# The sample sequences' attention moved among the query heads of the dense tiles, the gate one-hots split otherwise between VectorE and ScalarE, and the dense stage's first loads moved ahead

## The chip, the cores and the metric

The kernel runs on one core of one Trainium2 chip. The metric is the device time of one launch in microseconds. Most executions of one program agree within 0.3%. Profile times are counted from the first instruction of the one profiled execution, on the engines PE (TensorE), DVE (VectorE), ACT (ScalarE), POOL (GpSimd) and SP (SyncE, which only issues transfers here).

## The reference, cut to what matters

One layer of a streaming encoder, everything in f32, on 640 tokens: a prompt of 512 (four tiles of 128 rows) and eight sample sequences of 16 new frames, each with 256 cached frames (one more tile of 128 rows).

```
z = rmsnorm(x) @ w_in                      # FoX q,k,v,forget; MLA latents
prompt:  FoX (8 heads, causal, forget bias) and MLA (8 heads, block-causal) over 512 keys
samples: the same for 16 queries over 256 cached + 16 new keys, 8 sequences
x += concat(FoX out, MLA out) @ w_o
h = rmsnorm(x)
q = rmsnorm(h @ w_pq)                      # 8 PEER heads, two halves of 128
s1, s2 = q halves @ sub_keys               # 128 first and 128 second keys
top 16 of each half, top 16 of their sums -> 16 experts of 128*128, gates = softmax
out = sum over a token's 128 experts: gate * gelu(u_e . h) * v_e
y = rmsnorm(x + out)
```

## The kernel before, in words

Each engine has one hand-written instruction stream; semaphores are the only order between them. The five tiles are in two groups, `TILES = [(0, 1, 2), (3, 4)]`. The **dense tiles** 0 to 2 (group 0) get their PEER output from full matrix products over all 16,384 experts with a gate matrix that is zero almost everywhere. The **gathered tiles** 3 and 4 (group 1; tile 4 holds the samples) fetch their experts' rows by index with indirect DMAs.

1. **Projections** (0 to 208 us). `h @ w_in` in three f32r passes a product (high by high, high by low, low by high). The FoX query projection is transposed and cut by columns into 256 and 384 (`copy_projection`, L699 to L703; `pe`, L939 to L942).
2. **Attention of tiles 0 to 2.** `PLAN` (L62) lists steps `(kind, head pair c, query tile i)`, `FIRST` = 24 of them. A step has scores, row maximum (DVE), exponentials (ACT), normalising (DVE), transposes (PE), a copy (ACT) and `values` (PE), spread over three rounds of the loop.
3. **Output projection and norm of tiles 0 to 2** (`project_out`, `norm`, `transpose_h2`).
4. **Group 0's PEER queries**, eight heads: `queries` (32 passes on PE), `copy_queries` (ACT), `key_scores` (PE), `copy_scores` (ACT), then on DVE `half_choices` (top 16 of each half) for each head and `pair_choices` for each two heads. POOL turns the chosen positions into expert numbers (`decode`, L577), 16 to 20 us a pair.
5. **The other attention**: 4 MLA steps of tile 3, then for each `c` a FoX step of tile 3 and two sample steps. Once the choices are known (`turn_choices` transposes them, ACT copies them into `gT`, `i1T`, `i2T`), 13 of the 48 **gate turns** run among these steps.
6. **`later()`** (L369): the output projections and norms of tiles 3 and 4, group 1's queries and choices, and the other 35 gate turns, in one order that DVE, ACT and PE share.
7. **The dense stage**, 128 blocks of 128 experts (L1232 to L1248): 24 passes of 384 columns (`hh`, `hl` by `uh`, `ul`) and 18 of 512 columns (`values_block`); beside it DVE, ACT and POOL do the gathered tiles, 2 experts for each token a block.

A gate turn is 8 tokens (`PART`). For each token `bsel` is the one-hot row of its 128 second keys, and `asel` the one-hot row of its 128 first keys times the gates; PE multiplies them (`sum_gates`) into the token's 128 by 128 gate matrix, ACT copies it from PSUM into `stage` (`evict`), and each 4 turns a 2 MB store takes `stage` to DRAM. Of the eight `asel`, DVE makes six already scaled, and two plain in one instruction, which ACT scales (`scale_two`). `bsel` and `asel` have two buffers:

```
if k >= 2:
    dve.wait_ge(sel_used, 2 * k - 2)
```

The dense stage is opened by DVE (L1593 to L1599), after the last choices, the expert numbers `eidx` and four clears. SP loads the first `peer_u` block, then waits for all of `eidx`, and only inside the loop issues the next `ub`, the first `vb` and the gates `gbuf`; POOL gathers all its first rows after `eidx`.

Of the kernel before, what the change touches and what calls it, by code (L numbers as in the profile page):

```python
# [7 lines left out]
F32 = mybir.dt.float32  # L8
# [3 lines left out]
ALU = mybir.AluOpType  # L12
# [40 lines left out]

# [7 lines left out]
PLAN = [(kind, c, i) for kind in ("mla", "fox") for c in range(4) for i in (2, 0, 1)]  # L62
FIRST = len(PLAN)
PLAN += [("mla", c, 3) for c in range(4)]
FOX_AGAIN = len(PLAN)
for c in range(4):
    PLAN += [("fox", c, 3), ("sample", 2 * c, 0), ("sample", 2 * c + 1, 0)]
ALL = len(PLAN)
FOX_START = PLAN.index(("fox", 0, 2))
GATES_FROM = FOX_AGAIN + 2  # L70
IN_SLOTS = ALL + 3 - GATES_FROM
IN_STEP = 20
QUERY_ORDER = [("queries", 0), ("scores", 0), ("queries", 1), ("scores", 1)] + [
    (step, h + n) for h in range(2, PH, 2) for step in ("queries", "scores") for n in range(2)]
# [4 lines left out]
    "eps_col": 16512, "ident": 16544, "stat": 17056, "dgw": 17120, "ones": 17120, "small": 17632, "cb": 17888,  # L79
    "gfin": 17888, "fk": 18688, "x2X": 18688, "vbuf3": 21984, "yout": 21984, "gkv": 28928, "bfb": 29440,  # L80
    "gq": 29600, "pB": 30624, "hh": 30976, "kT": 30976, "qbd": 41216, "x2Y": 43264, "qrs": 45312, "gm": 49312,
    "zS": 49408, "ga": 51456, "keysY": 51456, "selb": 51456, "vb3": 54528, "gffn": 55552, "w_ukT": 55552,
    "eidx": 58624, "hl": 59648, "lfs": 59648, "selh": 60736, "pC": 62784, "qps": 62784, "prob": 66880,
    "h2Y": 71936, "nc3": 79168, "pq2Y": 80128, "uh0": 80128, "w_oY1": 80128, "fv": 80192, "scbY": 84224,
    "uh1": 84224, "fq": 90432, "iota": 90432, "acth": 90944, "idxX": 90944, "selT": 90944, "ub0": 94016,
# [8 lines left out]
    "krl": 181920, "ckvn": 184480, "c_rrow": 187040, "pA": 187680, "zT": 187680, "choX": 189824,  # L94
    "idxY": 189824, "ub2": 189824, "w_oX3": 189824, "candY": 192704, "qmS": 195872, "latT": 196288,
    "wpqX1": 196288, "actl": 197056, "pqY": 197056, "oTX": 198016, "ncT": 199968, "gbuf": 200128,
    "ckTs": 200384, "w_oY2": 200384, "nc_mid": 202016, "vn": 202560, "pq2X": 204480, "kTs": 206656,
    "h_hi0": 208160, "w_oY0": 208576, "w_oX1": 210304, "candX": 215360, "w_oY3": 216768, "h_hi1": 218400,
    "ckr": 221888, "pqX": 221888, "krTs": 223936, "ub3": 224704,
}  # L100

def peer_step_kernel(nc, t_in, t_out):

# [3 lines left out]
    with ExitStack() as ctx:  # L108
# [220 lines left out]
        def outs_before(n):  # L329

            if n >= FIRST:
                return 8 + n - FIRST - 1
# [1415 lines left out]
```

## Time and profile before

| | |
|---|---|
| median of 3 runs | 2002.46 us (2001.95 to 2002.55) |
| the profiled execution's own time | 2003.78 us |
| its span, first to last instruction | 2002.0 us |
| PE busy | 1811.4 us (90%) |
| DVE busy | 1584.2 us (79%) |
| ACT busy | 772.1 us (39%) |
| POOL busy | 952.5 us (48%) |
| chain that ended last, by engine | PE 80%, DVE 13%, DMA 2%, ACT 2%, POOL 1%, issue 1% |
| dense stage, steady part | 923 to 1985 us |

The span is cut into 40 equal slices; a digit is the busy share in tenths, 9 is 90% or more:

```profile
PE   6999998965999977536999999999999999999998
DVE  5305532997553688985999999999999999999999
ACT  4321621122443454413434443444344434443443
PEclk8999999987878998867999999999999999999999
```

The right part of the row is the dense stage, in which PE is always busy. Left of it PE and DVE take turns in being full. A busy PE is modelled: each pass is drawn with its drain, so the distance from one start to the next tells more than a pass's length.

### The profile page before, as it was taken

Reading aid. Unit: us, or ns where it says so; the run is one execution under the profiler, and the core shown is the slowest. Engines: PE = TensorE matmul, PEld = TensorE weight load, DVE = VectorE, ACT = ScalarE, POOL = GpSimd, SP = SyncE. Lnnn points to the kernel's source line nnn. Section 1 sums busy time; section 2 is a strip of 40 time slices with the busy share of each in tenths; the row PEclk is TensorE's granted clock in tenths of the full one; section 3 lists DMA queues with packets and bytes.
Section 4 is the critical chain, followed back from the end, with each engine's and each line's share of the span. In section 5 each row is a group of like instructions: output and inputs, shape, how many; then the busy total and the mean of one; then the engine's idle time right before and its main releaser. Section 6 shows DMA issues by size and latency. Waiting matters only on the chain.

```text
span 2002.0 us, 28007 instructions
## 1 busy us (share of the span) xinstructions
PE 1811.4 (90%) x9103; PEld 1499.5 (75%) x9103; DVE 1584.2 (79%) x3299; ACT 772.1 (39%) x1277; POOL 952.5 (48%) x779
## 2 busy tenths in 40 slices
PE   6999998965999977536999999999999999999998
PEld 4882645643786766425999999999999999999997
DVE  5305532997553688985999999999999999999999
ACT  4321621122443454413434443444344434443443
POOL 0003000363000011255777777777777777767772
PEclk8999999987878998867999999999999999999999
DMA  6110302210324432239999999999999999999994
GB/s 241 43 62 2 127 23 85 84 56 28 128 96 168 168 148 106 84 123 365 405 386 409 405 395 393 401 404 394 399 400 406 388 404 397 404 393 400 400 405 190
DMA packets 161626, 516.26 MB, mean 258 GB/s; under 512 B 18048, under 2 KB 51776, under 8 KB 155808
## 3 DMA queue, kind: packets, MB, share of 16 engines
q0 software_dynamic: 73728, 268.47, 34.0%
q1 hardware_dynamic: 86112, 221.89, 29.6%
q10 hardware_dynamic: 1728, 25.17, 3.1%
q8 instruction: 32, 0.52, 0.1%
q14 instruction: 26, 0.21, 0.0%
HBM read 484.62 MB, written 30.84 MB: 257 GB/s over the span
## 4 chain that ended last, share of the span: by engine, by line
PE 80%; DVE 13%; DMA 2%; ACT 2%; POOL 1%; issue 1%; SPq 0%; DVEq 0%; ACTq 0%; POOLq 0%
PE ps L1225 26%; PE ps L1241 9%; PE ps L1242 9%; PE ps L1243 9%; PE ps L1118 4%; PE ps L1093 4%; PE ps L1162 3%; PE ps L943 2%; PE ps L945 2%; PE ps L944 2%; PE ps L1074 1%; DVE bsel L1509 1%; PE ps L1050 1%; DVE asel L1516 1%; DMA vb<-in_peer_v 1%
## 5 line engine op out<-in xcount | busy, mean ns | idle before, releaser
L627 POOL DMA_INDIRECT ubuf<-in_peer_u,ix x256 | 382.6, 1494 | 156.2 <-POOL ix L652 109.1
L627 POOL DMA_INDIRECT vbuf<-in_peer_v,ix x256 | 395.1, 1543 | 78.0 <-issue 78.0
L1241 PE MATMUL ps<-hh,uh 128*128 128x384 f32 x1024 | 348.9, 341 | 38.8 <-DVE ul L1265 19.8
L1242 PE MATMUL ps<-hl,uh 128*128 128x384 f32 x1024 | 346.4, 338 | 0.0
L1243 PE MATMUL ps<-hh,ul 128*128 128x384 f32 x1024 | 345.1, 337 | 0.0
L1611 DVE SCALAR_TENSOR_TENSOR ubuf<-ubuf,h2Y 128x1024 f32<-128x1024 f32 x256 | 302.8, 1221 | 5.3 <-DMA ubuf<-in_peer_u,ix 5.3
L1225 PE MATMUL ps<-vh,acth 128*128 128x512 f32 x774 | 242.9, 395 | 0.0
L1225 PE MATMUL ps<-vh,actl 128*128 128x512 f32 x774 | 242.0, 394 | 0.0
L1225 PE MATMUL ps<-vl,acth 128*128 128x512 f32 x774 | 241.7, 393 | 0.0
L889 ACT ACTIVATE vh<-vb 128x1024 fp32r<-128x1024 f32 x128 | 135.9, 1062 | 255.3 <-PE ps L1225 255.1
L1241 PEld LDWEIGHTS ps<-hh,uh 128*128 128x128 f32 x1024 | 193.5, 189 | 45.6 <-DVE ul L1265 20.3
L1242 PEld LDWEIGHTS ps<-hl,uh 128*128 128x128 f32 x1024 | 193.6, 189 | 5.2
L1243 PEld LDWEIGHTS ps<-hh,ul 128*128 128x128 f32 x1024 | 193.3, 189 | 0.0
L1265 DVE TENSOR_TENSOR vl<-vb,vh 128x1024 fp32r<-128x1024 f32 x128 | 156.5, 1223 | 25.6 <-ACT vh L889 25.5
L1225 PEld LDWEIGHTS ps<-vl,acth 128*128 128x128 f32 x774 | 145.5, 188 | 34.6
L1225 PEld LDWEIGHTS ps<-vh,actl 128*128 128x128 f32 x774 | 145.3, 188 | 33.5
L1162 PE MATMUL ps<-asel,bsel 128*128 128x128 f32 x768 | 114.0, 311 | 58.9 <-DVE asel L1516 41.3
L1635 DVE SCALAR_TENSOR_TENSOR x2Y<-vbuf,wts,x2Y 128x1024 f32 x128 | 163.8, 1280 | 0.0
L1631 DVE SCALAR_TENSOR_TENSOR x2Y<-vbuf,wts,x2Y 128x1024 f32 x128 | 163.8, 1280 | 0.0
L1225 PEld LDWEIGHTS ps<-vh,acth 128*128 128x128 f32 x774 | 143.4, 188 | 23.0
L1265 DVE TENSOR_TENSOR ul<-ub,uh 128x1024 fp32r<-128x1024 f32 x129 | 157.5, 1221 | 0.0
L1162 PEld LDWEIGHTS ps<-asel,bsel 128*128 128x128 f32 x768 | 107.8, 223 | 64.8 <-issue 64.4
(351 smaller groups left out, 2828.0 us busy)
## 6 DMA issues: line engine op xcount, KB each, us to landing
ub<-in_peer_uT SPq DMA_DIRECT2D x129, 512.0 KB, 6.8
vb<-in_peer_v SPq DMA_DIRECT2D x128, 512.0 KB, 6.9
gate_matrix<-stage ACTq DMA_DIRECT2D x12, 2048.0 KB, 7.0
gbuf<-gate_matrix SPq DMA_DIRECT2D x64, 384.0 KB, 11.6
wpqX<-in_wpq SPq DMA_DIRECT2D x8, 1024.0 KB, 5.0
wpqY<-in_wpq SPq DMA_DIRECT2D x8, 1024.0 KB, 5.1
w_oX<-in_w_o SPq DMA_DIRECT2D x4, 1024.0 KB, 7.9
kTs<-in_past_k SPq DMA_DIRECT2D x8, 512.0 KB, 4.0
```

The costliest lines, as they stand in the source:

```text
L627: nc.gpsimd.indirect_dma_start(out=dst[slot][:, e, :], out_offset=None, in_=t_in[table], in_offset=bass.IndirectOffsetOnAxis(ix[:, slot, e ...
L889: A(vh[:, s % 2], vb[s][:], ACT.Copy).then_inc(vh_ready, 1)
L1093: last = mm(ps[:, 2 * (t % 2) + j], GR[g].oT[:, c, at * P:(at + 1) * P], GR[g].w_o[c // 2][:, c % 2, j * 512:(j + 1) * 512], start=(c == 0 ...
L1162: last = mm(ps[:, 6 + half, j * P:(j + 1) * P], bsel[:, k % 2, tok], asel[:, k % 2, tok], start=True, stop=True)
L1225: ins = mm(ps[:, 2 * d + half], a[:, d * P:(d + 1) * P], v[:, half * 512:(half + 1) * 512], start=False, stop=last_block and n == 2, skip_ ...
L1241: mm(ps[:, 6 + slot, 0:NTD], uh[slot][:, k], hh[:, k], start=(k == 0), stop=False)
L1242: mm(ps[:, 6 + slot, 0:NTD], uh[slot][:, k], hl[:, k], start=False, stop=False)
L1243: last = mm(ps[:, 6 + slot, 0:NTD], ul[s][:, k], hh[:, k], start=False, stop=(k == KD - 1))
L1265: V.tensor_tensor(low, full, high.bitcast(F32), ALU.subtract).then_inc(done, 1)
L1611: ins = V.scalar_tensor_tensor(out=ubuf[s][:, e], in0=ubuf[s][:, e], scalar=1.0, in1=row(h2Y), op0=ALU.mult, op1=ALU.mult, accum_out=dots[ ...
L1631: V.scalar_tensor_tensor(out=row(x2s), in0=vbuf[s][:, 0], scalar=wts[:, s, 0:1], in1=row(x2s), op0=ALU.mult, op1=ALU.add).then_inc(half_do ...
L1635: V.scalar_tensor_tensor(out=row(x2s), in0=vbuf[s][:, 1], scalar=wts[:, s, 1:2], in1=row(x2s), op0=ALU.mult, op1=ALU.add).then_inc(acc_don ...
```

## The change: what it does

- **Attention.** `PLAN` now takes all four prompt tiles in one loop, in the order 3, 0, 2, 1 (32 steps), and then the eight samples. The FoX query projection is cut into 512 and 128 columns (`fqS`).
- **Samples among heads.** Each of group 0's eight heads is now followed, on every engine, by a part of a sample: PE does queries, sample scores, the transposes of the sample before, key scores, the values of the sample before. Sample h uses the banks 4 to 7; its outputs lie in columns 384 to 511 of banks 6 and 7, beside its transposes, so the next transposes wait until DVE has copied them out. Group 0's queries and scores have one buffer in place of two.
- **Output projections of tiles 3 and 4**, their norms and `turn_choices` follow before `later()`.
- **All 48 gate turns are in `later()`.** DVE makes four of eight `asel` scaled and four plain in one instruction (`SCALED`), which ACT scales. The ring of `bsel` and `asel` has four buffers (`RING`).
- **The dense stage's first loads.** The store's layout is `[P, 16, CHUNKS, 256]`, so that a load of gates is one run of 3 KB in a partition (1 KB before) and a store has runs of 1 KB (16 KB before). Before the loop SP loads `ub` 0 and 1, `vb` 0 and the first gates as soon as the gate matrix is stored; in the loop it is one block further ahead. `eidx` comes in two parts: with the first, POOL gathers `ubuf` 0 and 1 early.
- Keys are loaded once (`keysT`), and the SBUF map is laid out anew.

```
-PLAN = [(kind, c, i) for kind in ("mla", "fox") for c in range(4) for i in (2, 0, 1)]
+PLAN = [(kind, c, i) for kind in ("mla", "fox") for c in range(4) for i in (3, 0, 2, 1)]
 FIRST = len(PLAN)
+PLAN += [("sample", b, 0) for b in range(DB)]
...
+            turn = 0
+            behind = {("start", 0): 2, ("normed", 3): 1, ("normed", 4): 2, ("queries", 0): 2, ("scores", 0): 1,
+                      ("queries", 1): 2, ("scores", 1): 1}
...
-                behind[stages[-1]] = 4
+                behind[stages[-1]] = 6
...
@@ SP @@
+            for h in range(2, PH):
+                sp.wait_ge(pq_done, h - 1)
+                load_query_weights(0, h)
+                load_keys(h)
+                if h > 2:
+                    load_values(h - 1)
...
             load_u(slice(0, 1), 0)
             for k in range(2):
                 sp.wait_ge(g_stored[k], 8 * CHUNKS)
+            load_u(slice(1, 2), 1)
+            load_v(slice(0, P), 0)
+            for q in range(4):
+                load_gates(slice(0, 1), slice(0, 1), q)
             sp.wait_ge(x2_folded, 2 * TD)
-            sp.wait_ge(eidx_ready, 1)
+            sp.wait_ge(eidx_ready, 2)
...
@@ POOL @@
+                if pair == 1:
+                    pool.wait_ge(eidx_ready, 1)
...
+                    gather_rows(ubuf, "peer_u", range(2), u_loaded)
@@ ACT @@
+            for h in range(PH):
+                copy_queries(0, h)
+                if h >= 1:
+                    copy_transposed(FIRST + h - 1)
+                copy_scores(0, h)
+                exponentials(FIRST + h)
...
-                for j in range(PART - 2, PART):
+                for j in range(PART - SCALED, PART):
...
@@ PE @@
+                if n > FIRST:
+                    pe.wait_ge(o_copied, PAIRS + n - FIRST)
...
+            for h in range(PH):
+                queries(0, h)
+                scores(FIRST + h)
+                if h >= 1:
+                    transpose_probabilities(FIRST + h - 1)
+                key_scores(0, h)
+                if h >= 1:
+                    sample_values(h - 1)
+            project_out(TD)
+            transpose_probabilities(ALL - 1)
+            sample_values(DB - 1)
...
+            project_out(TD + 1)
+            turn_choices()
@@ DVE @@
-                if k >= 2:
-                    dve.wait_ge(sel_used, 2 * k - 2)
+                if k >= RING:
+                    dve.wait_ge(sel_used, 2 * (k - RING) + 2)
...
+            row_max(FIRST)
+            normalise(FIRST)
+            for h in range(1, PH + 1):
+                items = half_choices(0, h - 1)
+                some(items, 8)
+                if h >= 2:
+                    copy_out(FIRST + h - 2)
+                some(items, 12)
+                if h < PH:
+                    row_max(FIRST + h)
+                some(items, 4)
+                if h < PH:
+                    normalise(FIRST + h)
...
+                if h % 2 == 0:
+                    finish(pair_choices(0, h // 2 - 1))
+            dve.sem_inc(gap_ready, 1)
+            gate_values(0)
+            norm(TD)
+            norm(TD + 1)
+            low_part(hl[:], GR[0].h2T[:], hh[:], hh_ready, 1, hl_ready)
...
+                    if x == 1:
+                        indices(slice(0, 2 * TK)).then_inc(eidx_ready, 1)
```

## Rows read from the trace of the kernel before

**Rows 1.** Busy time by stage: stretch, length, each engine's busy us, then PEclk, DMA, GB/s.
```profile
317.00:427.00 110.00, 106.44 (x449) 70.98 (x450) 81.22 (x466) 20.60 (x38) 31.61 (x24) 0.99 0.22 77
500.00:615.00 115.00, 114.81 (x686) 91.74 (x687) 61.41 (x178) 50.25 (x105) 3.22 (x12) 0.77 0.34 118
664.00:880.00 216.00, 148.18 (x900) 132.31 (x900) 187.09 (x692) 100.12 (x163) 37.03 (x37) 0.87 0.31 120
923.30:1985.00 1061.70, 1061.70 (x5315) 961.98 (x5316) 1021.37 (x1397) 447.53 (x665) 799.24 (x620) 1.00 1.00 392
```
**Rows 2.** Timeline of PE at the FoX query projection: start us, length us, what [idle before].
```profile
113.92 0.39 PE L945 MATMUL ps<-wv_hi,h_lo 128*128 128x512 f32 x1
114.15 0.28 PE L943 MATMUL ps<-h_hi,wq_hi 128*128 128x256 f32 x1
...
121.16 0.28 PE L943 MATMUL ps<-h_hi,wq_hi 128*128 128x256 f32 x1
```
**Rows 3.** Timeline of PE, attention steps of tile 3.
```profile
495.65 1.09 PE L1050 MATMUL ps<-ident,prob 128*128 128x128 f32 x8
...
497.70 1.13 PE L1019 MATMUL ps<-kT,fq 64*128 64x512 f32 x4
```
**Rows 4.** Timeline of PE: group 0's queries and scores, then a sample step.
```profile
371.97 1.58 PE L1131 MATMUL ps<-keysX,pqX 128*128 128x128 f32 x12
...
374.65 20.89 PE L1118 MATMUL ps<-h2TX,wpqX 128*128 128x384 f32 x64
...
503.78 0.67 PE L1032 MATMUL ps<-kTs,qbd 128*32 128x272 f32 x8
...
507.06 1.95 PE L1162 MATMUL ps<-asel,bsel 128*128 128x128 f32 x16
508.85 0.53 PE L1074 MATMUL ps<-probT,vs 128*128 128x32 f32 x4
...
513.38 0.44 PE L1032 MATMUL ps<-kTs,qbd 128*32 128x272 f32 x4
```
**Rows 5.** Timeline of DVE: where a half of group 0 begins, a pair, the next half.
```profile
380.93 0.18 DVE L1441 RECIPROCAL rsX<-rtX 128x3 f32<-128x3 f32 x1
...
388.65 0.43 DVE L1454 TENSOR_TENSOR v16X<-v16X,rsX 128x96 f32<-128x96 f32 x2
...
402.89 0.17 DVE L1441 RECIPROCAL rsX<-rtX 128x3 f32<-128x3 f32 x1
```
**Rows 6.** Timeline: group 0's last decode, the last copied table, an output projection.
```profile
466.39 4.80 POOL L587 TENSOR_TENSOR onehot2X<-onehot2X,i16fX 128x1536 f32<-128x1536 f32 x1 [17.06 <-DVE onehot2X L1485]
...
485.83 0.49 ACT L852 ACTIVATE i2T<-ps 128x384 f32<-128x384 f32 x1 [0.35 <-PE ps L1147]
...
643.40 13.90 PE L1093 MATMUL ps<-w_oY,oTY 128*128 128x512 f32 x32
```
**Rows 7.** Timeline of DVE and ACT: a gate turn; a half of group 1, a late turn.
```profile
502.00 1.22 DVE L1509 TENSOR_TENSOR bsel<-iota,i2T 128x1024 f32<-128x1024 f32 x1
...
503.47 1.62 DVE L1516 TENSOR_SCALAR asel<-iota,i1T,gT 128x128 f32<-128x128 f32 x6
...
503.59 0.69 ACT L815 ACTIVATE asel<-asel,gT 128x128 f32<-128x128 f32 x2 [1.30 <-DVE asel L1511]
...
504.93 1.90 ACT L827 ACTIVATE stage<-ps 128x512 f32<-128x512 f32 x2
...
852.23 0.16 DVE L1441 RECIPROCAL rsY<-rtY 128x2 f32<-128x2 f32 x1
...
857.62 3.39 DVE L1509 TENSOR_TENSOR bsel<-iota,i2T 128x1024 f32<-128x1024 f32 x1
```
**Rows 8.** Chain of waits, group 1's queries two heads apart: start us, us, what.
```profile
767.12 6.92 PE ps L1118 x32
...
820.87 6.92 PE ps L1118 x32
```
**Rows 9.** Timeline of PE where the dense stage's second block begins.
```profile
923.27 0.69 PE L1241 MATMUL ps<-hh,uh 128*128 128x384 f32 x1 [19.84 <-DVE ul L1265]
```

More of the change, by code:

```diff
@@ L369, in later @@
         def later():
-            turn = IN_SLOTS
-            behind = {("start", 0): 3, ("out", 3): 1, ("out", 4): 1, ("normed", 3): 1, ("normed", 4): 1, ("queries", 0): 1,
-                      ("scores", 0): 1, ("queries", 1): 1}
-            stages = [("start", 0), ("up", 0), ("out", 3), ("out", 4), ("normed", 3), ("normed", 4),
+            turn = 0
+            behind = {("start", 0): 2, ("normed", 3): 1, ("normed", 4): 2, ("queries", 0): 2, ("scores", 0): 1,
+                      ("queries", 1): 2, ("scores", 1): 1}
+            stages = [("start", 0), ("normed", 3), ("normed", 4),
                       ("queries", 0), ("scores", 0), ("queries", 1), ("scores", 1)]
@@ L1078, in values @@
                     v = ckr[:, s, k] if k < 2 else ckn[0:DS, s]
-                    last = mm(out[:, P:2 * P], v, pT[rows, 1, k * P:(k + 1) * P], start=(k == 0), stop=(k == 2))
+                    last = mm(out_cols(n, 1), v, probTS[rows, 1, k * P:(k + 1) * P], start=(k == 0), stop=(k == 2))
                 last.then_inc(pv_done, 1)
@@ L1161, in sum_gates @@
                         tok = 4 * half + j
-                        last = mm(ps[:, 6 + half, j * P:(j + 1) * P], bsel[:, k % 2, tok], asel[:, k % 2, tok],
+                        last = mm(ps[:, 6 + half, j * P:(j + 1) * P], bsel[:, k % RING, tok], asel[:, k % RING, tok],
                                   start=True, stop=True)
@@ L1531, in _, with finish @@
             dve.wait_ge(keys_loaded, 32)
-            def choices(pair):
-                for s in range(2):
-                    yield from half_choices(0, 2 * pair + s)
-                yield from pair_choices(0, pair)
-            for pair in range(PH // 2 - 1):
-                for _ in choices(pair):
-                    pass
-            remaining = choices(PH // 2 - 1)
-            for n_ in range(FIRST, ALL + 4):
-                if n_ < FOX_AGAIN:
-                    for _ in range(IN_STEP):
-                        next(remaining, None)
-                if n_ == FOX_AGAIN:
-                    for _ in remaining:
-                        pass
-                    dve.sem_inc(gap_ready, 1)
-                    gate_values(0)
-                if n_ < ALL:
-                    row_max(n_)
-                if FIRST + 1 <= n_ <= ALL:
-                    normalise(n_ - 1)
-                k = n_ - GATES_FROM
-                if 0 <= k < IN_SLOTS:
-                    make_gates(k)
-                if n_ >= FIRST + 4:
-                    copy_out(n_ - 4)
+            def finish(items):
+                for _ in items:
+                    pass
@@ new lines, in some @@
+            def some(items, count):
+                for _ in range(count):
+                    next(items, None)
+            row_max(FIRST)
[11 more added lines that the diff above has]
+                    normalise(FIRST + h)
+                finish(items)
+                if h == PH:
+                    copy_out(ALL - 1)
+                    dve.wait_ge(up_done, 1)
+                    V.tensor_copy(GR[1].oT[:, 4:8, P:2 * P], ps[:, 4].rearrange("p (c k) -> p c k", c=4)).then_inc(lat_copied, 1)
+                if h % 2 == 0:
+                    finish(pair_choices(0, h // 2 - 1))
```

473 lines of the change are left out of this document (221 added, 252 removed), and 19 rows, old and new, of the table AT.

## The prediction

> **What bounds the kernel now.** The busy table by stage comes first. In the dense stage PE is busy 1061.7 of 1061.7 us at a granted clock of 1.00 [rows 1]: it is bound by PE's passes, and none of these is changed, so its pace (8.4 us a block) is taken as it is. What can move is when it begins. Before it the stages differ: in group 0's queries PE is busy 106 of 110 us, in the second attention 115 of 115 at a clock of only 0.77, and in `later()` DVE 187 of 216 with PE at 148 [rows 1]. So the part ahead of the dense stage is bound by PE first and by DVE afterwards, and each engine has room while the other is full: in the second attention DVE uses 61 of 115 us [rows 1]. The timeline at the dense stage's opening is the last view: PE stands idle for 19.84 us before its second block, waiting for DVE's `ul` [rows 9].
>
> I follow the new order from 317 us, where group 0's queries begin, to the opening, which is now at about 893 us, 30 us ahead of the second block at 923 [rows 9].
>
> **1. FoX query projection: +7 us.** A pass of 512 columns takes 0.23 us from start to start (113.92 to 114.15). 24 passes of 256 and 24 of 384 take 121.16 - 114.15 = 7.01 us [rows 2], 0.292 us for one of each. There are 96 such couples. With 0.23 for the 512 and x for the 128 columns, the change is 96 * (0.23 + x - 0.292). No f32r pass of 128 columns is in the trace. Below, x is half of the 256-column share, about 0.06: nothing. Above, it is a whole f32 product of 128 columns, two passes of 1.09/8 = 0.136 us [rows 3], 0.27: +20 us. The nearest row is one such pass: 96 * (0.23 + 0.136 - 0.292) = +7. PE is full there, so it is on the path. The Trainium skill ("TensorE: Matmul & The Clock Gate", section "Back-to-back issue gap") gives about 81 ns for 128 columns in a sustained stream; by it the term would be +2, and no run here shows it yet.
>
> **2. Tile 3 in the first attention: +30 us.** One step of tile 3 costs PE 8 transposes and 16 value passes, 497.70 - 495.65 = 2.05 us, and scores of 1.13 us with about 0.6 of bf16 bias passes behind them [rows 3]: 3.8 us. Eight of them: 30. The first attention is PE's already, so nothing hides it. Its bounds are 25 (some of PE's small waits absorbed) and 35. Group 0's queries begin at 317 + 7 + 30 = 354.
>
> **3. Heads with samples: 195 us.** Two heads' query passes take 20.89 us, so 10.4 a head, and key scores 374.65 - 371.97 = 2.7. A sample's scores and transposes take 507.06 - 503.78 = 3.3, its values 513.38 - 508.85 = 4.5 [rows 4]. Sum 20.9 us of PE a head. DVE has half_choices 388.65 - 380.93 = 7.7 a head, and pair_choices 402.89 - 388.65 = 14.2 for each two heads [rows 5], and about 2.5 for a sample (estimate): 17.3 a head, less than PE. So PE bounds it, but for one new wait: a sample's transposes wait for DVE's copy_out of the sample before. On odd heads DVE is still in pair_choices when PE gets there. On an even head DVE can normalise only when ACT has done the exponentials behind the key scores' copies, some 22 us after the head's start; then 14.2 of choices, 1 to 2 of the half's rest, and 2.4 of the next half's first eight pieces bring copy_out to 40 or 41 us, while PE wanted it at 20.9 + 13. That is 7 us of idle PE, on heads 3, 5 and 7: behind the waiting transposes stand key scores, the sample's values and the next queries, and nobody else can use PE. 8 * 20.9 - 5 (the first head has no sample behind it) + 3 * 7 = 183, and +12 for stretches at half clock, between nothing (clock 0.99 in the queries now) and 50 (rival C): 195. SP's loads, now keys and values between query weights, wait one head at a time and come a head or two early; POOL's added keys come ahead of the next decode.
>
> **4. Projections of tiles 3 and 4, and the tables: 62 us.** PE does one projection (13.9 [rows 6]), the last transposes and values; DVE copies and begins the last pair_choices at about +23. The positions for the first decode are ready 12.4 us later (14.2 less the last one-hot), and from there to the last table it takes 486.3 - 466.4 = 19.9 us now [rows 6]: +55. The rounding of `hh` and the remainder `hl`, 3,072 columns each at bsel's 1.22 us for 1,024 [rows 7], add some 7: +62. Norms of tiles 3 and 4 and the second projection lie under the decode. Bounds 57 and 70.
>
> **5. `later()`: 252 us.** A gate turn costs DVE 503.47 + 1.62 - 502.00 = 3.09 us now; two scaled one-hots go (0.27 each), and 256 plain columns come (0.3): 2.8. ACT: two scalings cost 0.69, so four 1.3, and two evictions 1.90 [rows 7]: 3.2 a turn. DVE's own sum: 48 * 2.8 = 134; eight halves of group 1 at 857.62 - 852.23 = 5.4 [rows 7], 43; four pairs at about 10 (14.2 by two tiles for three), 40; and three turns that fall under POOL's decode, where bsel takes 3.39 and not 1.22 [rows 7], some 4 us each: 12. Sum 230. Now two heads take 820.87 - 767.12 = 53.75 [rows 8], and the same prices give 2 * 5.4 + 10 + 8 * 3.09 + 4 = 49.5: waits of 9%. 230 * 1.09 = 251. PE and ACT together: 48 * 3.2 = 154, and for each of eight heads 6.92 of queries [rows 8] and 3 of copies and scores in which no gate moves, less an eviction that overlaps: 8 * 8 = 64, sum 218; then the last half and pair, 15, after the last turns: 233 with no waits. The two run side by side with a ring of four between: I take 252. Bounds: 230 and 300 (rival A).
>
> **6. Opening: 10 us** from the last pair to PE's first dense pass, clears included; 13 now. 354 + 195 + 62 + 252 + 10 = 873, against 893: -20 us.
>
> **7. First blocks: -20 us.** PE's 19.84 us [rows 9] end with `ul` of the second block, but DVE does this behind `vl` of the first, whose `vb` is only asked for in the loop, behind gates and eight gathers. Now `vb` 0, `ub` 1, the gates and the gathers of the first block lie in SBUF. What is late next is the second block's `vb`, asked for at the opening; DVE comes to it some 13 us later. Bounds: -12 if half a stall is left, -20. In steady state the transfers move 392 GB/s at a share of 1.00 [rows 1], so a deficit is made up slowly, and wider gate rows help little: nothing is booked.
>
> Sum: -40 us. The profiled execution's own 2003.8 becomes 1963.8; the runs' median stood 1.3 us below it: **1962 us**.
>
> **Rivals.**
>
> *A. Gate turns paced by PE and ACT, with DVE's choices in series (slower).* All 48 turns now stand in the open, where 13 were under attention, and ACT's turn of 3.2 us is longer than DVE's 2.8. If four buffers do not carry PE and ACT over a half and a pair, both kinds of work add up: 218 + 43 + 40 = 301, +49 on step 5, so 2011 us. It decides against the change when more than 40 of these 49 us are uncovered. For it: PE's waits on DVE in `later()`, 148 busy of 216 [rows 1]. Against: the ring holds 4 * 3.2 = 13 us, about a half with a pair.
>
> *B. Better cover (faster still).* Copy_out comes in time (-21), no half clock (-12), and `later()` at DVE's own 230 (-22): 1907 us at the best, 1930 with half of it. For it: DVE works at 0.87 of a stage now with two buffers [rows 1]. Against: steps 3 and 5 are each a chain over three engines.
>
> *C. TensorE's clock.* In the second attention PE was busy all the time, and yet the granted clock was 0.77 [rows 1], that is 1.2 GHz for nearly half the time: sample steps went with it. If step 3 runs at 0.77, 8 * 20.9 / 0.77 = 217 and some of the 7 us waits: +35 on 195, so 1997 us. Against: 0.99 in the queries [rows 1], which fill half of each new head. The Trainium skill ("TensorE: Matmul & The Clock Gate", section "HAM oscillation — how this bites in real kernels") ties a cold clock to idle gaps of PE. The trace doesn't agree here, with 0.77 where PE shows no gap; by that rule only the three waits of step 3 would turn the clock down, some 5 us, within what is booked.
>
> **How the numbers follow.** Forecast 0.62, with its own range 1938 to 1988; A 0.11; B 0.14; C 0.13. 0.2% (4 us, about what a measurement of this kernel tells from no change) is 1998.5 to 2006.5. Faster: the forecast, B and about two thirds of C, 0.84; the same 0.06; slower 0.10. Range: 1925 to 2003, which leaves out a part of A and of B.
>
> **What would show it.** PE's query projection with 128-column passes at 0.12 to 0.14 us (step 1); first attention 30 us longer (2); PE idle about 7 us before transposes on heads 3, 5 and 7, waiting for DVE's copies, and a clock over 0.9 (3); PE idle 15 us before the tables (4); turns 3.2 us apart on ACT, DVE with little waiting for `sel_used` (5); no idle of 20 us after the first dense block (7). The prediction is wrong if the dense stage's block takes longer than 8.4 us, if PE's first dense pass comes after 893 us, or if the stall at the opening returns under another load.

## The result, and the profile after

| | before | changed |
|---|---|---|
| median | 2002.5 us (2001.95 to 2002.82, 4 runs) | 1984.4 us (1976.5 to 1987.2, 4 runs) |
| ratio to before, 95% interval | | 0.9904 (0.9875 to 0.9932) |
| profiled execution's own time (span) | 2003.8 (2002.0) | 1987.2 (1985.4) |

The change is worth 18 us (14 to 25 by the interval), 16.6 between the two profiled executions. The forecast was 1962: the right sign, and less than half of the 40 us. The miss in the profiled execution is 1987.2 - 1963.8 = 23.4 us.

This is the span of the changed kernel in 40 slices, the same four lines as those shown of before:

```profile
PE   6999989999994877738999999999999999999998
DVE  5306462366558689998999999999999999999999
ACT  4312661222214667643443444344444444443443
PEclk7999999988776998979999999999999999999999
```

In slices 8 to 12 samples and group 0's heads now run side by side. TensorE is at 9 in all of them, where it stood at 6 and 5 in slices 9 and 10 before; VectorE, which was at 9, 9 and 7 in slices 8 to 10, is at 3, 6 and 6. PEclk falls from 9 to 7 there, and to 6 in slice 13. The dense stage's first pass now lies in slice 19; before, it stood at the end of slice 18.

Busy time by stage (stretch, length, each engine's busy us, PEclk, DMA share, GB/s): the heads with samples, the projections and tables, `later()` to the last pair, and the dense stage from its second block, to be read against [rows 1]:

```profile
357.00:559.40 202.40, 195.28 (x821) 132.87 (x821) 111.54 (x591) 55.76 (x101) 50.89 (x54) 0.83 0.28 94
559.40:628.00 68.60, 43.52 (x126) 22.22 (x125) 41.85 (x131) 7.37 (x10) 19.43 (x13) 0.72 0.09 31
628.00:889.00 261.00, 186.14 (x1180) 168.44 (x1180) 227.84 (x739) 164.53 (x328) 50.46 (x45) 0.91 0.41 141
909.00:1977.00 1068.00, 1068.00 (x5353) 965.32 (x5351) 1026.97 (x1406) 452.12 (x672) 818.02 (x624) 1.00 1.00 396
```

The dense stage runs as before, full and at clock 1.00. The heads are TensorE's, 195 of 202 us, but at 0.83. The stage behind them is nobody's: TensorE 44 and VectorE 42 of 69 us. `later()` is nearest to VectorE, 228 of 261.

TensorE where the dense stage and its second block begin:

```profile
898.67 0.66 PE L1261 MATMUL ps<-hh,uh 128*128 128x384 f32 x1 [18.41 <-DVEq L1622]
...
909.02 0.34 PE L1261 MATMUL ps<-hh,uh 128*128 128x384 f32 x1
```

The second block follows the first without idle time; before, 19.84 us stood there [rows 9]. But the first pass comes at 898.7, 6 us later than before (893.0), where the prediction had 873.

Where the 23.4 us of the miss are, by the prediction's steps:

| step | booked | measured | difference |
|---|---|---|---|
| 1, 2: group 0's queries begin at | 354 | 357.0 | +3.0 |
| 3: heads with samples | 195 | 202.3 | +7.3 |
| 4: projections, tables, first gate turn | 62 | 68.6 | +6.6 |
| 5: `later()` to the last pair | 252 | 261.0 | +9.0 |
| 6: opening | 10 | 9.8 | -0.2 |
| 7: first blocks | -20 | -22.3 | -2.3 |

All four of the long terms ahead of the opening were booked too small, and they add up; within step 3 a larger error is hidden by another of the other sign. The experiments ask what each of them hangs on.

### The profile page after: what moved, and what is told of

It reads as the page before. It is cut to its first block, busy times and chain, and to the rows that moved or that the text cites. A ratio compares the mean times of both kernels' runs of the same rounds, so it can differ in the third digit from the quotient of the medians.

```text
span 1985.4 us, 28031 instructions
## 1 busy us (share of the span) xinstructions
PE 1822.4 (92%) x9103; PEld 1502.2 (76%) x9103; DVE 1574.4 (79%) x3204; ACT 814.3 (41%) x1387; POOL 977.7 (49%) x779
## 4 chain that ended last, share of the span: by engine, by line
PE 80%; DVE 11%; ACT 6%; issue 2%; DMA 1%; ACTq 0%; SPq 0%; DVEq 0%
PE ps L1245 27%; PE ps L1261 9%; PE ps L1263 9%; PE ps L1262 9%; PE ps L1137 5%; PE ps L1110 3%; PE ps L1184 2%; PE ps L954 2%; PE ps L955 2%; PE ps L956 2%; ACT stage L846 2%; PE ps L1086 1%; ACT asel L836 1%; PE ps L1152 1%; PE ps L1061 1%
## 5 line engine op out<-in xcount | busy, mean ns | idle before, releaser
L625 POOL DMA_INDIRECT ubuf<-in_peer_u,ix x256 | 391.8, 1531 | 156.0 <-POOL ix L670 109.0
L625 POOL DMA_INDIRECT vbuf<-in_peer_v,ix x256 | 405.4, 1584 | 79.0 <-issue 77.7
L1261 PE MATMUL ps<-hh,uh 128*128 128x384 f32 x1024 | 345.4, 337 | 18.4 <-DVEq L1622 18.4
L1184 PE MATMUL ps<-asel,bsel 128*128 128x128 f32 x768 | 109.1, 302 | 64.6 <-ACT stage L846 53.1
L1184 PEld LDWEIGHTS ps<-asel,bsel 128*128 128x128 f32 x768 | 101.8, 213 | 70.7 <-issue 62.7
```

Of the source, the lines that this page charges most:

```text
L625: nc.gpsimd.indirect_dma_start(out=dst[slot][:, e, :], out_offset=None, in_=t_in[table], in_offset=bass.IndirectOffsetOnAxis(ix[:, slot, e ...
L1184: last = mm(ps[:, 6 + half, j * P:(j + 1) * P], bsel[:, k % RING, tok], asel[:, k % RING, tok], start=True, stop=True)
L1261: mm(ps[:, 6 + slot, 0:NTD], uh[slot][:, k], hh[:, k], start=(k == 0), stop=False)
```

## Experiments

Each kernel was timed against the kernel before on the same chip; three chips were used, on which the kernel before had medians from 2002.9 to 2005.0 us, so two kernels timed on different chips compare to some 2 us. Line numbers of the edited kernels differ by a few.

Half-clock time is the time at 1.2 GHz. For a stretch it is 2 * (1 - PEclk) * its length; the figures below are from the same clock records before they are rounded, counted like all times from the first instruction. Three of the expectations below use a reading that set these records some 10 us too late against the instructions: 56 to 66 us of half clock in the heads of the changed kernel, "some 8 us" behind a sample's values, and "near 20 us" with spread values. Counted rightly it is 60 to 69 us in the five executions, the half clock begins for the most part among the values, and the last figure is 18.

**The changed kernel again.**

> The changed kernel again, beside the three others, to see its own spread and whether the profiled execution (1987 us, granted clock 0.948) is typical. Theory: the four executions so far lie between 1976.5 and 1987.2 us and the fastest has the highest mean granted clock (0.955), so the spread is stretches of TensorE at half clock ahead of the dense stage; it will again be 1976 to 1988 us, slow ones with the lower clock. Rival: the spread comes from transfers in the dense stage, and the time does not follow the clock.

Measured: 1982.8 us (1977.8 to 1985.2, 6 runs), ratio 0.9885 (0.9865 to 0.9906). The two executions below 1980 had a granted clock of 0.952 and 0.953, the two near 1985 had 0.950, so the spread goes with the clock. It is the measure for the experiments that follow. Its profiled execution has the same stages as the first, with group 0's queries at 353.2 in place of 357.0.

**Two one-hots for ScalarE in place of four: the part that the change is named after.**

```
-SCALED = 4
+SCALED = 2
```

> Undoes the part that the change is named after: VectorE scales six of a turn's eight first-key one-hots and ScalarE two, as before; all else as in the changed kernel. In the changed kernel's stage of gate turns (628 to 889 us, 261 us) VectorE is busy 228 and waits 28 for used buffers. Theory (the two engines are balanced): VectorE's turn grows by 0.28 us, 13 us over 48 turns, ScalarE's falls by 0.6, and a half to all of VectorE's 28 us of waits goes: the stage takes 250 to 270 us, the time moves by -8 to +8 us. Rival 1 (VectorE sets the pace alone): the stage takes 270 to 276, about +12 us. Rival 2 (TensorE and ScalarE set the pace, as in rival A of the prediction): the stage takes 235 to 248 us, the kernel gets 13 to 25 us faster.

Measured: 1980.2 us (1973.7 to 1982.9, 6 runs), ratio 0.9876 (0.9855 to 0.9896): no difference from the changed kernel that can be told. Its gate-turn stage, the same columns, and VectorE's longest group of waits there (us in total, times, longest us):

```profile
619.40:875.70 256.30, 185.66 (x1180) 167.78 (x1180) 238.77 (x835) 139.41 (x232) 43.00 (x45) 0.89 0.42 144
```
```profile
DVE bsel L1526 <- PE ps L1184: 12.7, 6, 9.0
```

The same row of the changed kernel:

```profile
DVE bsel L1526 <- PE ps L1184: 27.8, 13, 9.2
```

VectorE works 11 us more (239 against 228) and waits 15 us less. So the split of the one-hots stands near a balance, where it gives nothing; the 18 us are not from it.

**Two buffers in place of four.**

```
-RING = 4
+RING = 2
```

> Undoes the ring alone: two buffers of one-hots in place of four, all else as in the changed kernel. Theory (the four buffers carry TensorE and ScalarE over a half's and a pair's choices on VectorE, 5.4 and 10 us): with two they stand for most of each, the gate-turn stage grows from 261 by 15 to 40 us, and the kernel is 15 to 40 us slower than the changed one, 2000 us or more. Rival (VectorE's own sum of 228 us sets the stage, and the ring only moves its waits about): less than 6 us.

Measured: 2005.3 us (2001.5 to 2011.5, 10 runs), ratio 1.0017 (1.0006 to 1.0027). Against the 1982.8 of the changed kernel that is 22 us, and the same row of waits reads:

```profile
DVE bsel L1526 <- PE ps L1184: 50.1, 29, 6.4
```

The stage takes 284.6 us. The ring is what keeps rival A away: with two buffers the change, which put all 48 turns in the open, loses all that it gained.

**The dense stage's first loads late again.**

```
             load_u(slice(0, 1), 0)
             ...
-            load_u(slice(1, 2), 1)
-            load_v(slice(0, P), 0)
-            for q in range(4):
-                load_gates(slice(0, 1), slice(0, 1), q)
             sp.wait_ge(x2_folded, 2 * TD)
             sp.wait_ge(eidx_ready, 2)
             ld(gfin[:], t_in["gfin"]).then_inc(x2_loaded, 16)
+            for q in range(4):
+                load_gates(slice(0, 1), slice(0, 1), q)
+            load_u(slice(1, 2), 1)
+            load_v(slice(0, P), 0)
```

> Undoes the early loads of the dense stage alone: the first gates, the second peer_u block and the first peer_v block are issued only after all expert numbers are ready, gates first, as in the kernel before; the gathers and the loop stay as changed. Theory: the stall before the second block returns, 12 to 22 us (it was 19.84), so 12 to 22 us slower than the changed kernel. Rival: the stall was the queueing behind the gathers and the loop's order, and the loads' place alone is worth less than 8 us.

Measured: 1997.6 us (1992.1 to 2000.3, 10 runs), ratio 0.9962 (0.9947 to 0.9978), 14.7 us over the changed kernel. TensorE's second block:

```profile
915.28 0.69 PE L1261 MATMUL ps<-hh,uh 128*128 128x384 f32 x1 [12.89 <-DVE ul L1285]
```

The stall is back, behind the same `ul`, with 12.9 of the 19.84 us. Its cause is the one that step 7 of the prediction names, the first `vb`: ScalarE waits for its load, and VectorE's `vl`, which stands ahead of the `ul`, waits for ScalarE:

```profile
ACT L900 <- DMA vb<-in_peer_v: 30.9, 1, 30.9
DVE vl L1285 <- ACT vh L900: 18.5, 1, 18.5
```

The other 7 do not come back; this kernel keeps the early gathers and the loop's order. So the place of six loads alone is worth 14.7 us. What single parts are worth when undone doesn't add up to the whole: the ring was worth 22, and the change 18.

**The last pair's choices ahead of the last copy.** VectorE, GpSimd and TensorE in the changed kernel, behind the heads:

```profile
582.76 0.46 DVE L1402 COPY oTY<-ps 64x64 f32<-64x64 f32 x2 [15.49 <-PE ps L1091]
```
```profile
598.93 4.88 POOL L599 TENSOR_TENSOR onehot2X<-onehot2X,i16fX 128x1536 f32<-128x1536 f32 x1 [39.52 <-DVE onehot2X L1502]
...
618.49 0.49 POOL L604 TENSOR_TENSOR e1X<-onehotX 128x48 f32<-128x48 f32 x2
```
```profile
559.34 16.72 PE L1110 MATMUL ps<-w_oY,oTY 128*128 128x512 f32 x32
...
619.08 0.87 PE L1169 MATMUL ps<-ident,gateX 128*128 128x128 f32 x3 [15.85 <-issue]
```

VectorE waits 15.5 us for the last sample's values, which TensorE does behind a projection of 16.7 us; only then come the choices, the decode, and the tables. The values need not be waited for:

```
+                if h % 2 == 0:
+                    finish(pair_choices(0, h // 2 - 1))
                 if h == PH:
                     copy_out(ALL - 1)
                     ...
-                if h % 2 == 0:
-                    finish(pair_choices(0, h // 2 - 1))
```

> One move on VectorE after group 0's last half: the last pair's choices come ahead of the copy of the last sample's outputs, in place of behind it. In the changed kernel VectorE stands idle 15.5 us (567.3 to 582.8) for that sample's values, which stand behind a projection on TensorE, and GpSimd's last decode starts only after the choices. Theory (the miss in step 4 and more is this chain): the decode starts 18 us earlier, the tables wait for TensorE's second projection (603 us) and no longer for the decode (619), the first gate turn comes at about 612 in place of 628, and the kernel is 12 to 17 us faster, about 1970 us. Rival: the two norms of tiles 3 and 4, which stand ahead of the first gate turn on VectorE, take its place, and it gains less than 5 us.

Measured: 1964.4 us (1963.9 to 1972.7, 5 runs), ratio 0.9816 (0.9792 to 0.9839), 18.4 us faster than the changed kernel, a little more than the 12 to 17 expected. TensorE's tables now stand behind its own projection:

```profile
594.45 1.45 PE L1110 MATMUL ps<-w_oY,oTY 128*128 128x512 f32 x3
595.73 0.49 PE L1169 MATMUL ps<-ident,gateX 128*128 128x128 f32 x3
```

The step from the first projection to the first gate turn falls from 68.6 to 52.8 us. Two lines of order were worth as much as the whole change.

**`hh` and `hl` into the idle time.** On top of it:

```
             root_norm(TD)
+            act.wait_ge(lat_copied, 1)
+            A(hh[:], GR[0].h2T[:], ACT.Copy).then_inc(hh_ready, 1)
             root_norm(TD + 1)
             ...
-            A(hh[:], GR[0].h2T[:], ACT.Copy).then_inc(hh_ready, 1)
...
             norm(TD)
+            low_part(hl[:], GR[0].h2T[:], hh[:], hh_ready, 1, hl_ready)
             norm(TD + 1)
-            low_part(hl[:], GR[0].h2T[:], hh[:], hh_ready, 1, hl_ready)
```

> The last pair's choices first, as in the run before (1964 us), and in addition the rounding of hh on ScalarE and the remainder hl on VectorE moved from behind the table copies into the idle time before TensorE's second projection. Theory: VectorE's first gate turn follows the third table's copy at once, 6 us earlier than in that run (606 to 600 us), and the kernel takes about 1958 us. Rival: the last norm or the decode, which the rounding slows, comes later instead, and it gains less than 2 us.

Measured: 1958.2 us (1955.2 to 1962.2, 5 runs), ratio 0.9775 (0.9761 to 0.9789), as expected. VectorE's first gate turn comes at 601.74, 4.5 us earlier than in the run before and not 6; it now follows the norm of tile 4, which ends a moment before. So a part of the rival is there as well, and the decode too ends 2.9 us later (595.8 against 592.9), with `hl` beside it:

```profile
591.08 3.79 DVE L1286 TENSOR_TENSOR hl<-h2TX,hh 128x3072 fp32r<-128x3072 f32 x1 [0.28 <-ACT hh L870]
...
600.44 1.28 DVE L1425 SCALAR_TENSOR_TENSOR h2Y<-x2Y,small,gffn 128x1024 f32<-128x1024 f32 x1
601.74 1.23 DVE L1527 TENSOR_TENSOR bsel<-iota,i2T 128x1024 f32<-128x1024 f32 x1
```

**Three one-hots for ScalarE.**

```
-SCALED = 4
+SCALED = 3
```

> The same with three of eight first-key one-hots scaled by ScalarE in place of four. With two, the gate-turn stage took 256 us with 14 us of VectorE's waits, with four 261 with 30. Theory (near a balance, flat): 254 to 260 us, and the time within 5 us of the kernel with four. Rival: three is the balance point with few waits, the stage takes 250 or less and the kernel is 8 us faster.

Measured: 1955.2 us (1954.0 to 1960.3, 5 runs), ratio 0.9764 (0.9751 to 0.9778); the stage takes 255.7 us. Flat, as the balance has it; this kernel is the base of the next.

**What turns TensorE's clock down in the heads: fewer value passes.**

```
+                kept = (0,) if b < DB - 1 else (0, 1, 2)
                 for c in range(4):
-                    for k in range(3):
+                    for k in kept:
                         ...
-                for k in range(3):
+                for k in kept:
                     ...
```

> Leaves out part of the computation: of samples 0 to 6 only the first 128 of 272 keys are used in the value products (5 of 15 passes a sample in the program's own count), so their outputs are not the reference's. All else as in the changed kernel. In its heads stage (group 0's first query pass to the first projection, 196 to 202 us in five profiled executions so far) TensorE runs at half clock for 56 to 66 us, mostly in the query passes that follow a sample's values by some 8 us. Theory (the short value passes turn the clock down): the half-clock time of the stage falls below 25 us, and the stage takes 150 to 160 us, 40 or more shorter than before, of which only 7 * 3.6 = 25 are the passes themselves. Rival 1 (the clock falls with TensorE's waits and the stage's mixture, not with these passes): half-clock time stays above 45 us and the stage shortens by 25 at most. Rival 2: VectorE, with 17 us a head, then sets the pace, and new idle times of TensorE keep the clock down: stage 160 to 175 us with TensorE idle 15 us or more.

Measured: 1956.3 us (1953.0 to 1959.7, 2 runs), ratio 0.9765 (0.9745 to 0.9785). The heads stage, and TensorE before the transposes of head 3:

```profile
354.20:534.30 180.10, 152.84 (x681) 101.46 (x681) 109.83 (x584) 53.10 (x95) 48.02 (x50) 0.87 0.30 105
```
```profile
430.23 1.51 PE L1061 MATMUL ps<-ident,probS 128*128 128x128 f32 x6 [9.08 <-DVE latT L1405]
```

TensorE runs at half clock for 47 us of the stage in place of 69, and the stage is 22 us shorter. Both numbers of my theory fell, and both of rival 1 came in. The idle time of rival 2 is there too, three waits of 9.08 us, though the stage is longer than its 175. Where the half clock lies tells more than its sum. Three stretches in order of time, the second from inside the first long wait:

```profile
373.00:421.00 48.00, 48.00 (x223) 29.90 (x222) 27.56 (x160) 19.51 (x36) 0.62 (x3) 1.00 0.37 120
425.20:442.20 17.00, 11.97 (x46) 10.33 (x47) 11.10 (x59) 5.60 (x11) 16.01 (x14) 0.50 0.09 35
442.30:471.00 28.70, 28.70 (x129) 17.26 (x128) 17.99 (x104) 8.90 (x15) 0.82 (x5) 1.00 0.30 101
```

The first holds two samples' value passes and no wait, at full clock. Each half-clock stretch behind the first head begins inside one of the three waits, and none begins at values. In the changed kernel there are nine such stretches: six begin inside a run of value passes, and three within 1 us of the end of one of its three waits before transposes, 2.4 us each. So both seem to turn the clock down; this run made the one shorter and the other longer, and can't weigh them.

**The copy ahead of the pair.** In the changed kernel the same three waits are 2.39, 2.29 and 2.40 us:

```profile
435.17 0.72 PE L1048 MATMUL ps<-krTs,qrs 32*128 32x272 f32 x2
438.28 1.26 PE L1061 MATMUL ps<-ident,probS 128*128 128x128 f32 x6 [2.39 <-DVE latT L1404]
```

On the base with three one-hots for ScalarE:

```
                 some(items, 8)
-                if h >= 2:
+                if h % 2 == 0:
                     copy_out(FIRST + h - 2)
...
                 if h % 2 == 0:
+                    if h < PH:
+                        copy_out(FIRST + h - 1)
                     finish(pair_choices(0, h // 2 - 1))
```

> The last kernel (last pair first, hh early, three scaled; 1955 us) with one more move on VectorE: on the heads that are followed by a pair's choices, the copy of the sample's outputs comes ahead of the pair and not behind it in the next half. Theory (TensorE's waits before transposes on heads 3, 5 and 7, 2.4 us each, hang on this order alone, and part of the half clock hangs on them): no wait there, the heads stage falls from 199 to 185 to 192 us, the kernel is 7 to 14 us faster, 1941 to 1948. Rival: the wait only moves to the values or to the next head, as VectorE's chain of two heads (45.6 us at the least, by the run with few values) is nearly as long as TensorE's: less than 4 us.

Measured: 1944.5 us (1944.45 to 1947.6, 5 runs), ratio 0.9700 (0.9673 to 0.9727), 10.7 us faster. The heads stage falls from 199.1 to 185.8 us, as the theory had it:

```profile
352.90:538.70 185.80, 185.76 (x821) 124.58 (x821) 114.88 (x586) 55.79 (x101) 46.05 (x49) 0.87 0.32 102
```

TensorE is busy in all of it, and still at 0.87. Without the waits (5.6 us in the base) the half-clock time went from 66 to 49 us; the 49 stand with no wait at all. Behind the first head there are seven half-clock stretches, and each begins inside one of the seven runs of value passes. One of them, with what lies before and behind it (the run of values goes from 410.9 to 416.6 us):

```profile
397.10:414.00 16.90, 16.90 (x92) 11.57 (x90) 4.40 (x25) 5.40 (x9) 0.00 (x0) 1.00 0.32 104
414.10:420.90 6.80, 6.80 (x16) 4.44 (x16) 4.77 (x21) 1.75 (x5) 0.00 (x0) 0.50 0.39 102
420.90:437.90 17.00, 17.00 (x91) 11.46 (x89) 16.57 (x88) 4.92 (x8) 7.56 (x3) 1.00 0.30 102
```

**Value passes spread among query passes.**

```
-                queries(0, h)
+                queries(0, h, value_passes(h - 2) if h >= 2 else iter(()))
                 scores(FIRST + h)
...
                 key_scores(0, h)
-                if h >= 1:
-                    sample_values(h - 1)
-            project_out(TD)
+            project_out(TD, value_passes(DB - 2))
```

(`queries` and `project_out` take one value pass after each pass of their own; VectorE's copies move to the 20th item of a half and the 14th of a pair.)

> On top of that, each sample's value passes are no longer in one run behind the key scores but one after each query pass of the next head (the last but one among a projection's); VectorE's copies come later by the same. The number of passes is unchanged. Theory (the run with few values showed half clock only at the waits: a run of short passes turns the clock down, spread ones do not): half-clock time of the heads stage falls below 25 us from 56 to 66, and the stage is 12 us or more shorter than in the kernel without the spreading. Rival 1: spread passes lower the clock as well, the stage stays within 4 us. Rival 2: the later copies make TensorE wait before the transposes, and the stage is longer.

Measured: 1947.3 us (1945.1 to 1954.8, 5 runs), ratio 0.9717 (0.9687 to 0.9748): no gain. The heads and the stage behind them:

```profile
354.20:531.60 177.40, 168.61 (x791) 106.88 (x791) 106.87 (x538) 53.43 (x96) 37.39 (x43) 0.95 0.31 107
531.60:590.70 59.10, 46.23 (x155) 24.60 (x155) 51.87 (x182) 9.46 (x15) 34.24 (x24) 0.83 0.10 37
```

The theory on the clock stands: 18 us at half clock in place of 49. The stage is 8.4 us shorter and not 12, and 30 value passes fewer are in it (791 in place of 821), since one sample's went among the projection; with the next stage, 59.1 against 49.2 us, nothing is gained. TensorE waits again in the heads, though for the most part not as rival 2 had it:

```profile
PE ps L1044 <- POOL krTs L621: 4.7, 2, 2.3
PE ps L1118 <- DMA w_oY<-in_w_o: 2.7, 1, 2.7
PE ps L1062 <- DVE latT L1412: 1.4, 2, 1.2
```

Only the third row stands before transposes. The first row has two waits before a sample's scores, for the new keys that GpSimd copies in, and the second one wait for the projection's weights.

**Group 1's queries one head ahead.** On the kernel with the copy first:

```
-            stages = [("start", 0), ("normed", 3), ("normed", 4),
-                      ("queries", 0), ("scores", 0), ("queries", 1), ("scores", 1)]
+            stages = [("start", 0), ("normed", 3), ("normed", 4), ("queries", 0), ("scores", 0)]
             for h in range(PH):
                 stages.append(("half", h))
-                if h + 2 < PH:
-                    stages += [("queries", h + 2), ("scores", h + 2)]
+                if h + 1 < PH:
+                    stages += [("queries", h + 1), ("scores", h + 1)]
```

> The copy first (without the spreading), and in the gate-turn stage the queries of group 1 run one head ahead of the choices and not two, so that VectorE has a half's choices to do while TensorE does queries. VectorE's waits for used buffers were 28 us with four scaled and 20 with three, most of them behind the first four heads' queries. Theory (they hang on the clumped queries): waits fall below 10 us, the stage from 256 to 246 us or less, the kernel is about 8 to 10 us faster than with the copy first alone. Rival: VectorE then waits for scores, or the end of the stage, without turns behind the last half, is a chain of its own: within 3 us, or slower.

Measured: 1939.3 us (1937.2 to 1940.1, 5 runs), ratio 0.9666 (0.9640 to 0.9692), 5.2 us faster; the stage goes from 257.3 to 248.3. VectorE's two longest waits:

```profile
DVE rsY L1457 <- ACT rtY L823: 8.0, 1, 8.0
DVE bsel L1525 <- PE ps L1183: 4.1, 1, 4.1
```

Waits for buffers fell from 19.9 to 4.1 us, as the theory had it. One wait of 8 us for the first head's scores is new, as the rival had it, and the gain is 5.2 us of the 8 to 10 expected.

**Both together.**

```
                 key_scores(0, h)
-            project_out(TD, value_passes(DB - 2))
+            sample_values(DB - 2)
+            project_out(TD)
```

(On VectorE copies and row maxima are moved to where their inputs have just ended.)

> Queries one head ahead (1939 us) together with the spread value passes, but without the three places at which the spreading lost its gain: the values of the last but one sample stand again in one run ahead of the projection, the row maxima on odd heads come before the half's choices, and the copies stand where their values have just ended. Theory (half clock in the heads stage hangs on the run of short passes, and the 59 us of the next stage on the projection's place): half-clock time of the stage stays near 20 us, the stage takes 168 to 178 us in place of 186, the next stage again 49 us, and the kernel takes 1927 to 1934 us. Rival: with full clock VectorE's chain of two heads, 45.6 us or 182 for eight, sets the stage, new waits take what the clock gives, and the kernel stays within 3 us of 1939.

Measured: 1928.4 us (1922.6 to 1929.6, 5 runs), ratio 0.9615 (0.9591 to 0.9640): 54 us under the changed kernel's 1982.8, 75 under before. The heads and the next stage:

```profile
353.40:523.10 169.70, 167.74 (x821) 107.44 (x821) 113.07 (x565) 55.75 (x101) 41.45 (x44) 0.98 0.33 112
523.10:577.70 54.60, 41.79 (x126) 21.35 (x125) 48.78 (x156) 7.15 (x10) 30.19 (x23) 0.80 0.10 39
```

The same 821 instructions on TensorE as in the changed kernel's heads take 169.7 in place of 202.4 us. The clock is 0.98, with 6 us at half clock, and two waits of 1 us are left. The kernel's time and the heads lie in the ranges expected; the next stage does not, it takes 5 us more than 49, with a wait of 8.09 us for the last copy, which VectorE does behind the last pair.

This run holds its own comparison, since the values of the last but one sample stand in one run there, from 517.4 us on. From 356.8 us to that run the clock is full, and it falls inside it:

```profile
356.80:520.60 163.80, 161.84 (x808) 103.62 (x806) 110.57 (x546) 53.98 (x97) 39.03 (x43) 1.00 0.32 109
520.70:527.40 6.70, 6.70 (x14) 3.71 (x14) 6.44 (x41) 1.67 (x5) 6.39 (x7) 0.50 0.01 3
```

## Why the prediction was wrong, point by point

The direction was right, and one step of seven carried it. Steps 1 to 6 were to give 20 us and took 6; step 7 was to give 20 and gave 22. The step that failed is the clock term of step 3: 12 us were booked for TensorE at half clock, and the runs showed 35, with the cause in the samples' value passes. Of these 23 us too little, 14 are hidden by waits that came out at 7 us in place of 21, which is why step 5 looks larger in the table.

- **Step 1, FoX query projection (+7).** Right in kind, a little dear. A 128-column pass takes 0.11 us from start to start, against the 0.136 that I took:

```profile
121.42 0.27 PE L954 MATMUL ps<-h_hi,wq_hi 128*128 128x128 f32 x1
121.53 0.28 PE L955 MATMUL ps<-h_lo,wq_hi 128*128 128x128 f32 x1
```

  With that the term is 96 * (0.227 + 0.112 - 0.292) = 4.5. The Trainium skill ("TensorE: Matmul & The Clock Gate", section "Back-to-back issue gap") has 81 ns; the trace differs, with 112 ns for these f32r passes at full clock.
- **Step 2, tile 3 (+30).** The first attention takes 213.5 to 307.6, 94 us in place of 60: +34, at the edge of the bounds.
- **Step 3, heads (195).** The size came out within 7 us by luck, because two errors cancel. Waits before transposes were where I put them, on heads 3, 5 and 7, behind VectorE's pair, but 2.4 us each and not 7: 7.1 in place of 21. TensorE itself came later to them; with the shorter heads of the run with few values they are 9.08. The clock term was mis-sized: 69 us at half clock are 34.6 us of lost passes, where I booked 12. 202.3 - 7.1 - 34.6 = 160.6 is what remains, and the 8 * 20.9 - 5 = 162 of the prediction is right. So rival C was here, at 0.83 and not 0.77, and I took the 0.99 of the queries for the evidence, when the 0.77 of the stage from which the samples came was the nearer row [rows 1]. C names the sample steps; what in them turns the clock down is now shown, the value passes standing in one run. With the same passes and no wait the clock is 0.87, and laid one by one among the queries it is 0.98. The waits have a part as well: without them the half-clock time fell from 66 to 49 us. The Trainium skill ("TensorE: Matmul & The Clock Gate", section "HAM oscillation — how this bites in real kernels") ties the cold clock to idle gaps; by it the copy first would have brought the clock to 1.00. The trace agrees for the three waits of 9 us, inside which the clock falls, and doesn't for a TensorE that is busy all the time.
- **Step 4, projections and tables (62).** The chain was named rightly, TensorE idle 15.85 us before the tables. It took 68.6 because the projection at its head began at half clock (16.7 against 13.9 us [rows 6]), and the decode with the copies behind it took 23 and not 19.9. What I did not ask is whether the chain had to stand in that order: I took VectorE's place in the code as given, and two moves there were worth 25 us (1982.8 to 1958.2).
- **Step 5, `later()` (252).** VectorE's own sum, 230, was right: 227.8. Its idle time, taken at 9% or 21 us from two late heads, was 33 us, 27.8 of it waits for used buffers. Three of these, behind the queries of the first, the third and the fourth head, are 20 us alone:

```profile
655.57 1.22 DVE L1526 TENSOR_TENSOR bsel<-iota,i2T 128x1024 f32<-128x1024 f32 x1 [5.47 <-PE ps L1184]
...
691.25 1.23 DVE L1526 TENSOR_TENSOR bsel<-iota,i2T 128x1024 f32<-128x1024 f32 x1 [9.24 <-PE ps L1184]
...
718.83 1.23 DVE L1526 TENSOR_TENSOR bsel<-iota,i2T 128x1024 f32<-128x1024 f32 x1 [4.98 <-PE ps L1184]
```

  In each of these queries TensorE moves no gate turn for 7 us; I had looked at the late heads, where a half's choices lie beside them. Rival A stayed away: with a ring of two the stage takes 24 us more, and the kernel 22.
- **Steps 6 and 7.** 9.8 us, and -22: the stall gone (-20.0), and 2.3 more since the second block no longer starts at half clock.

Of the tests that the prediction named, the idle time before the tables (15.85 us), the stall's end, 8.4 us a block and the place of the three waits held. The clock over 0.9 did not (0.83), nor the little waiting for used buffers (27.8 us). The first attention grew by 34 us and not 30, a 128-column pass takes 0.11 us and not 0.12 to 0.14, and ScalarE's turns stand 2.85 us apart where they follow one another, not 3.2. The first dense pass came at 898.7 us, behind the 893 that the prediction itself set as a sign that it is wrong. The mechanism was right and its size wrong: mostly the clock term of step 3, then the waits of step 5 and the projection of step 4 that began at half clock.

What stays open: how the rest of the 22 us of step 7, beside the early loads' 14.7, divides among the early gathers, the loop's order and the wider gate rows; what in a run of value passes turns the clock down, their shape (24 passes of 32 columns and 6 of 128) or the length that they give to the whole run of short passes, with transposes and key scores ahead of them; and why the changed kernel's executions spread over 10 us, beyond that it goes with the clock.

## What to carry to other kernels

When work of one stage is laid among another's, take the granted clock of the stage that the work comes from (0.77 here), not of the one that it goes to (0.99): the samples' value passes brought their half clock with them as long as they stood in runs (49 us without a wait), and lost it when they were laid one by one among long passes (6 us). Read an order on an in-order engine for waits that stand ahead of work that needs nothing of them; here one such wait (15.5 us of an idle VectorE) was worth as much as the whole change. Terms that are booked below the middle of their bounds (12 of 0 to 50 for the clock, 252 of 230 to 300 for `later()`) err to one side, and their errors add up, to 26 us over four rows here.

## What the runs showed of the hardware that was not expected

- TensorE's granted clock falls while TensorE is busy without a gap: 49 us at half clock in 185.8 us of which 185.76 are busy. In that stage runs of 30 value passes (24 of 32 columns, 6 of 128) stand between runs of 32 query passes of 384 columns; with the two alternating pass by pass it is 6 us in 169.7.
- An f32r pass of 128 columns costs nearly as much as one of 256 at full clock: 0.11 us from start to start here, against 0.12 in the trace of before (114.15 to 114.27 us), while one of 512 takes 0.23.
